# Storing the convolution's last input rows channel by channel, without transposes on TensorE

## The edit

The pieces TRU, the f32 identity `idf1` and the tile `cst` go. A new piece UH stands at step 7 of the groups 0, 4 and 8, directly behind that step: GpSimd waits for the eight parts of `uo`, halves them into `uh` (128 x 8 x 30 f32) in one operation, and stores `uh` as it lies, a channel to a partition. The outputs `c1p` and `c1s` take that order, the old state rows of the sample become an output of their own, and the host turns and joins them after the run. VectorE's write to `uo` now waits for GpSimd's halving of the group before, not for the transposes.

```diff
@@ work_order
-        if c == 3 and g > 0 and ends_sequence(g - 1):
-            out.extend([("TRU", g - 1, 0), ("TRU", g - 1, 1)])
+        if c == 7 and ends_sequence(g):
+            out.append(("UH", g, 0))
...
-    out.extend([("TRU", e, 0), ("TRU", e, 1), ("XT", e, 2), scaled_later.pop(0), ("XT", e, 3)])
+    out.extend([("XT", e, 2), scaled_later.pop(0), ("XT", e, 3)])
@@ build_program
-    c1p_d = dout("c1p", [2, 30, D])
+    c1p_d = dout("c1p", [2, 128, 8, 30])
-    c1s_d = dout("c1s", [30, D])
+    c1s_d = dout("c1s", [128, 8, NSAMPLE])
+    c1o_d = dout("c1o", [14, D])
-    idf1 = sb1("idf1", [128, 128], F32)
+    uh = sb1("uh", [128, 8, 30], F32)
-    cst = sb1("cst", [30, 1024], F32)
@@ tensor_program
-            elif kind == "TRU":
-                n_o = kept_rows(n)
-                at.wait_ge(uo_ready, 8 * (ENDS.index(n) + 1))
-                at.wait_ge(idf1_in, 16)
-                at.wait_ge(*free(*piece))
-                for cc in range(4):
-                    tr = pe.transpose(bank["pM"][0:n_o, cc * 128 : (cc + 1) * 128], uo[:, x * 4 + cc, 0:n_o], idf1[:, :])
-                tr.then_inc(full["pM"], 1)
@@ vector_program
-                    if n > 0:
-                        at.wait_ge(*complete("TRU", ENDS[ENDS.index(n) - 1], 1))
+                    at.wait_ge(uh_ready, ENDS.index(n))
                     dve.scalar_tensor_tensor(uo[:, x, 0:n_o], tb[:, x % 2, e - n_o : e], 1.0, bank["pB"][:, e - n_o : e], ALU.add, ALU.mult).then_inc(uo_ready, 1)
...
-            elif kind == "TRU":
-                n_o = kept_rows(n)
-                at.wait_ge(*complete(*piece))
-                at.wait_ge(c1_kept, 16 * ENDS.index(n))
-                dve.tensor_scalar(cst[0:n_o, x * 512 : (x + 1) * 512], bank["pM"][0:n_o, :], 0.5, None, ALU.mult).then_inc(out["pM"], 1)
@@ gpsimd_program
+            elif kind == "UH":
+                n_o = kept_rows(n)
+                k = ENDS.index(n)
+                at.wait_ge(uo_ready, 8 * (k + 1))
+                at.wait_ge(c1_kept, 16 * k)
+                pool.tensor_scalar(uh[:, :, 0:n_o], uo[:, :, 0:n_o], 0.5, None, ALU.mult).then_inc(uh_ready, 1)
+                at.wait_ge(uh_ready, k + 1)
+                pool.dma_start(out=c1s_d.ap() if n == 0 else c1p_d.ap()[k - 1], in_=uh[:, :, 0:n_o]).then_inc(c1_kept, 16)
@@ sync_program
-                sp.dma_start(out=c1s_d.ap()[0:14, :], in_=sc_d.ap()[16:30, :]).then_inc(c1s_kept, 16)
+                sp.dma_start(out=c1o_d.ap(), in_=sc_d.ap()[16:30, :]).then_inc(c1s_kept, 16)
...
-            elif kind == "TRU" and x == 1:
-                at.wait_ge(*copied("TRU", n, 0))
-                at.wait_ge(*copied("TRU", n, 1))
-                if n == 0:
-                    sp.dma_start(out=c1s_d.ap()[14:30, :], in_=cst[0:NSAMPLE, :]).then_inc(c1_kept, 16)
-                else:
-                    sp.dma_start(out=c1p_d.ap()[ENDS.index(n) - 1], in_=cst[:, :]).then_inc(c1_kept, 16)
@@ kernel (host)
-    c1p = cat("c1p")
+    c1p = f(cat("c1p").transpose(0, 3, 2, 1)).reshape(16, 30, 1024)
-    c1s = stk("c1s")
+    c1s = np.concatenate([stk("c1o"), f(stk("c1s").transpose(0, 3, 2, 1)).reshape(8, 16, 1024)], axis=1)
```

More of the change, by code:

```diff
@@ L393, in count_uses @@
             turn["T"] += 1
-        elif kind == "TRU":
-            use(piece, "pM")
     return table
@@ L602, in build_program @@
     cv_in = [sem("cv_in%d" % j) for j in range(4)]
-    fgb_in, idf1_in = sem("fgb_in"), sem("idf1_in")
+    fgb_in = sem("fgb_in")
     x_in = [sem("x_in%d" % j) for j in range(4)]
@@ L625, in build_program @@
     u4_in = [sem("u4_in%d" % j) for j in range(3)]
-    uo_ready = sem("uo_ready")
+    uo_ready, uh_ready = sem("uo_ready"), sem("uh_ready")
     mean2, std, inv_std, centered, normed, silu, c_ready = (sem(n) for n in ("mean2", "std", "inv_std", "centered", "normed", "silu", "c_ready"))
@@ L1466, in sync_program @@
                 layer0_done(at)
-                sp.dma_start(out=idf1[:, :], in_=cid_d.ap()).then_inc(idf1_in, 16)
                 sp.dma_start(out=fgb[:, :], in_=bcast_rows(fg_d, 1024)).then_inc(fgb_in, 16)
```

## The program it belongs to

```python
def _conv_layer(x, conv_state, norm_g, w_in, w_dw, b_dw, ln_g, ln_b, w_out):
    xn = _rmsnorm(x, norm_g)
    z = jnp.einsum('btd,de->bte', xn, w_in)
    a, b, g = jnp.split(z, [C_WIDTH, 2 * C_WIDTH], axis=-1)
    u = a * jax.nn.sigmoid(b)
    if conv_state is None:
        ctx = jnp.pad(u, ((0, 0), (CONV_WIDTH - 1, 0), (0, 0)))
    else:
        ctx = jnp.concatenate([conv_state.astype(u.dtype), u], axis=1)
    c = lax.conv_general_dilated(ctx, ...depthwise, 31 taps...) + b_dw
    c = jax.nn.silu(_layernorm(c, ln_g, ln_b)) * jax.nn.silu(g)
    y = x + jnp.einsum('btc,cd->btd', c, w_out)
    return y, ctx[:, -(CONV_WIDTH - 1):]
```

## Baseline

| | before |
|---|---|
| time, median of three runs | 1759.73 us |
| lowest run | 1758.30 us |
| profiled execution, first to last instruction, slowest core (core 6) | 1761.4 us |
| spans of the 8 cores | 1733.9 to 1761.4 us |
| TensorE (PE) busy | 1507.4 us, 86% |
| VectorE (DVE) / ScalarE (ACT) / GpSimd (POOL) busy | 51% / 51% / 33% |
| shares of the chain that ended last | PE 51%, DVE 14%, DMA 9%, issue 9%, ACT 6%, POOL 5% |
| DMA queue q1 (started by hardware) | 106,834 packets, 132.74 MB, 25.6% of 16 engines' span |
| DMA queue q0 (GpSimd's) | 22,608 packets, 39.01 MB, 11.4% of 16 engines' span |

### Profiler output for the unedited kernel

One profiled execution on the slowest core, in us unless ns is written; L12 is line 12 of the kernel. 1 busy time (PEld: TensorE's weight loads), 2 busy tenths in 40 slices (PEclk: granted clock), 3 DMA queues, 4 the chain that ended last, 5 costly groups with the idle time before them and its releaser, 6 DMA issues.

```text
span 1761.4 us, 39454 instructions; the slowest of 8 cores (1733.9 to 1761.4 us)
## 1 busy us (share of the span) xinstructions
PE 1507.4 (86%) x13286; PEld 896.1 (51%) x13476; DVE 904.3 (51%) x1808; ACT 902.2 (51%) x1852; POOL 577.5 (33%) x805
## 2 busy tenths in 40 slices
PE   2468899898999888999999766799999989999984
PEld 1234666666677545666777444344444444444431
DVE  1156666554645676666564430326365453636466
ACT  1134555667677445667777531435445343535352
POOL 2056555454444555555544440100101010110101
PEclk9679999999999999999999878999999999999998
DMA  7924422323221211221211233744544544554423
GB/s 135 181 61 75 76 77 67 84 67 97 56 73 38 73 55 55 73 73 38 73 49 50 80 72 71 191 111 135 156 133 141 158 148 132 147 147 135 156 73 146
DMA packets 129638, 174.27 MB, mean 99 GB/s; under 512 B 35106, under 2 KB 94806, under 8 KB 129442
## 3 DMA queue, kind: packets, MB, share of 16 engines
q1 hardware_dynamic: 106834, 132.74, 25.6%
q0 software_dynamic: 22608, 39.01, 11.4%
HBM read 133.77 MB, written 60.01 MB: 110 GB/s over the span
## 4 chain that ended last, share of the span: by engine, by line
PE 51%; DVE 14%; DMA 9%; issue 9%; ACT 6%; POOL 5%; SPq 4%; DVEq 1%; ACTq 0%; POOLq 0%; another core or an unknown queue 0%
PE pS L844 5%; PE pA L832 5%; PE pB L832 5%; PE pO L806 5%; PE pA L706 4%; DMA vo<-T 4%; PE pS L832 4%; PE pB L706 4%; PE pM L875 3%; PE pT L875 3%; PE pS L785 3%; SPq L1492 2%; PE pA L723 2%; DMA gd_scr<-gds 2%; DMA u_scr<-u 2%
## 5 line engine op out<-in xcount | busy, mean ns | idle before, releaser
L949 ACT ACTIVATE PT<-pS 128x512 bf16<-128x512 f32 (+2 forms) x390 | 214.0, 573 | 86.4 <-PE pS L785 85.4
L706 PE MATMUL pA<-w,xnT 128*128 128x512 bf16 x586 | 146.3, 389 | 20.3 <-DMA w<-w_in 15.8
L806 PE MATMUL pO<-VA,PT 128*128 128x130 bf16 x2176 | 146.1, 221 | 17.1 <-DVE T L1153 14.8
L706 PE MATMUL pB<-w,xnT 128*128 128x512 bf16 x588 | 145.4, 388 | 15.0 <-ACT T L931 11.3
L844 PE MATMUL pS<-U,cw 128*32 128x512 bf16 (+3 forms) x2560 | 128.1, 343 | 24.2 <-DMA U<-u_scr 15.8
L806 PEld LDWEIGHTS pO<-VA,PT 128*128 128x128 bf16 x2176 | 133.9, 99 | 24.6 <-issue 21.7
L949 ACT ACTIVATE PT<-pM 128x512 bf16<-128x512 f32 (+1 forms) x194 | 111.5, 575 | 59.4 <-PE pM L785 59.4
L785 PE MATMUL pS<-qT,KT 128*128 128x256 bf16 x726 | 132.2, 275 | 8.7 <-ACT PT L949 8.3
L1195 DVE SCALAR_TENSOR_TENSOR u<-tb,pB 128x512 bf16<-128x512 f32 (+2 forms) x72 | 45.3, 629 | 149.0 <-PE pB L832 123.4
L832 PE MATMUL pA<-XN,w1a 128*128 128x512 bf16 (+2 forms) x423 | 98.5, 379 | 8.9 <-ACT tb L975 4.4
L706 PEld LDWEIGHTS pA<-w,xnT 128*128 128x128 bf16 x640 | 61.8, 100 | 78.6 <-issue 23.8
(11 more groups left out here) (195 smaller groups left out, 3203.9 us busy)
## 6 DMA issues: line engine op xcount, KB each, us to landing
U<-u_scr SPq DMA_DIRECT2D x224, 135.0 KB, 3.0
x_scr<-xg SPq DMA_DIRECT2D x33, 512.0 KB, 2.6
x1n<-x_scr SPq DMA_DIRECT2D x33, 512.0 KB, 4.5
xg<-x SPq DMA_DIRECT2D x32, 512.0 KB, 3.8
xt<-x_scr POOLq DMA_DIRECT2D x32, 512.0 KB, 5.6
y<-xt SPq DMA_DIRECT2D x32, 512.0 KB, 2.7
ko<-T SPq DMA_DIRECT2D x32, 256.0 KB, 4.3
vo<-T SPq DMA_DIRECT2D x32, 256.0 KB, 4.4
```

The lines of the kernel that those rows point to most:

```text
L706: mm = pe.matmul(bank[b][:, :], input_of(piece[1])[:, dt, :], w0[:, j, dt, :], start=dt == 0, stop=dt == 7)
L806: mm = pe.matmul(bank[b][0:w, c * 130 : (c + 1) * 130], PT[:, p, k, o : o + w], values[:, key_slot(n, j), x, :], start=q == 0 and k == 0 a ...
L949: act.activation(out=PT[:, p % NPT, k, 0:e], in_=bank[b][:, 0:e], func=AF.Exp, scale=0.125).then_inc(out[b], 1)
```

## Measured

Run time went down by 0.68%.

| | before | after |
|---|---|---|
| median (runs) | 1760.64 us (5) | 1746.95 us (5) |
| lowest run | 1758.30 us | 1741.65 us |
| ratio, 95% interval | | 0.9932 [0.9911, 0.9953] |
| profiled execution, spans of the 8 cores | 1733.9 to 1761.4 us | 1723.6 to 1743.7 us |

A forecast was written before the change was run, and what follows sets the result against it. TensorE was taken to run without a gap through the second layer, except at three turnings: 9.2 + 7.9 + 3.3 = 20.4 us. With 3 to 5 given back, 16 us remain: 1744 us, between 1734 and 1756.

The forecast's parts named there:

- The cause: At the three places turning old last rows, TensorE loses time to order, not work, waiting for VectorE's copy; 20.4 us together.
- The place in group 5: Second turning of old last rows: 4.57 us wait, 6.4 us with transposes and issue, about 1.5 more for matmuls; 7.9 us.
- The place in group 1: First turning: 8.35 us of transposes and wait, VectorE held behind layer-norm statistics, about 0.8 more for slower matmuls; 9.2 us.
- the part given back: At the first turning, 3 to 5 us not gained: ScalarE and VectorE late behind an x1 load, DMA busy.
- The end: Kernel's end: chain from last gated product through two copies and four transposes to output projection, 3.3 us to gain.
- The step that failed: GpSimd's scaling by 0.5 and three stores were claimed to have no reader and lie off the path; no cost counted.
- The way to a slower kernel: Sample's row store, 1,024 pieces of 64 bytes, holds DMA engines 4 us, delaying convolution reloads: 1766 us; over 2% slower 0.02.

## Review

### Why the forecast held, and where its terms missed

The forecast was 1744 us, with 16 us to be gained; measured were 1746.95 us, 13.7 less than before.

**The cause: right.** It was said that TensorE lost its time to order and not to work: it stood for VectorE's copy of the first half out of the one bank that both halves of the transposes used. With the second half in a bank of its own, and every transpose, copy and store kept, the kernel took 1743.34 us, 0.9921 of the time before; the changed kernel takes 0.9932. With only a wait put back into the changed kernel at the two places in the middle of layer 1 (in the groups 1 and 5), their stages went from 41.7 to 46.3 us and from 44.0 to 49.6 us, against 46.9 and 51.2 before. So the main cause of the gain is that TensorE no longer waits on the shared bank, and not that the work is gone: eight f32 transposes cost TensorE 1.08 us when nothing stops them.

**The place in group 5: right in kind and nearly in size.** 7.9 us were counted (a wait of 4.57, transposes and issue, and 1.5 for matmuls at a fallen clock); the stage lost 7.2. TensorE had no other wait of size there (0.9 us idle in all after, on the mean of the cores). VectorE was held by the layer norm's statistics, as was said: 2.18 us, by ScalarE's part of them.

**The place in group 1: the amount right, its reasons only in part.** 9.2 us were counted and 3 to 5 of them given back; the stage lost 5.2, so 4.0 were given back (2.9 by the 40.6 us that the stage took in another execution with this place unaltered). The 3 to 5 were an estimate added up from no row, so that they held is in part luck. Two readings failed. VectorE was not held there by the statistics of the layer norm, which took 0.30 us: it stood 5.49 us (5.49 to 7.05 on the eight cores) ahead of an operation on x1, the layer's input, that a late load held up. And TensorE did not run without a gap there: from step 0 of group 1 to step 0 of group 2 it was idle for 13.6 us before, of which 4.7 were for ScalarE and 2.6 for the reload of U, the convolution's input, from DRAM. The reason named for the part given back was that ScalarE and VectorE are late behind a load of x1, with a busy DMA beside. TensorE's wait for ScalarE did grow, from 4.7 to 6.9 us. But with two of those loads issued some steps earlier it fell to 1.6 us and the stage did not get shorter: the wait for the reload of U rose from 3.1 to 8.3 us, and TensorE's idle time stayed at 10.2. So with x1 early, the way of `u` through DRAM and back sets the pace there. Why it is so slow stays open; whether the weight loads that run beside it are the reason was not tried.

**The end: a term mis-sized.** 3.3 us were counted for the transposes and copies between the last gated product of the norm and the output projection. That product's own 0.68 us and 0.24 us of issue lie in between and stay: 3.35 us became 0.92, so the term was 2.4. A product's start in the chain was taken for its end.

**The step that failed: "GpSimd's scaling by 0.5 and its three stores have no reader and lie off the path."** They have no reader, but they have successors. With scaling and store placed behind the last step, GpSimd stood 27.39 us for the last `u`, and two loads of 512 KB behind them in its order, issued some 27 and 20 us ahead of that `u` before, went out 2.3 us after it. They met the last reload of U, which landed in 7.1 us where it took 2.9, and on seven of eight cores TensorE stood 1.45 to 2.41 us ahead of the last convolution, where every core had stood 0.98. The stage from the last `u` to the end went from 73.4 to 71.8 us; with only the order on GpSimd changed, loads first, it took 70.2 in one execution. Two other runs with the order of the change took 71.1 and 70.9, so 0.6 to 1.5 us of the gain was lost there. The Trainium skill says in "PSUM — Partial Sum Buffer", Engine vs sequencer instructions, that the queues of ScalarE, VectorE and GpSimd are strict FIFO. The 27.39 us agree, as the two loads behind that wait went out before the last `u` once they stood ahead of it. The Trainium skill also says in "Trainium Kernel Development and Optimization", Key Constraints, that DMAs issued from the SP, ACT and POOL queues run on the same 16 engines and interleave. The landing of U, 7.1 us beside the loads and 2.9 without, agrees.

**The way to a slower kernel did not come about.** It was that the sample's store of 1,024 pieces of 64 bytes would crowd the DMA engines, up to 1766 us. In the trace that store is 16 packets of 4,096 bytes, and all three stores added 128 packets to GpSimd's queue. The steps around it (step 0 of group 0 to step 3 of group 1) took 70.9 us before and after. The price per packet came from the profile's page, but the number of packets was read off the shape of the tile, not off any row.

### What to carry to other kernels

When two pieces in a row share a bank that another engine empties in its own order, price the wait, not the work: a second bank gave as much here as taking the work away. On the engine that takes over such a piece, look at what stands behind it in that engine's order, transfers above all, and put what waits for the newest data last. Where two transfers come late side by side, as the loads of x1 and the reload of U did here, moving one of them forward only renames the wait.

### What was not expected of the hardware

The eight cores run the same program on data of the same size, and yet reach the first step of layer 1 at 1012.5 to 1037.1 us before and 1017.3 to 1037.5 after, and it is another core that is last (6, then 5). From step 5.3 to step 6.0 the same cores agree within 0.5 us before and 0.1 us after. The spread of layer 0 is larger than the whole gain and decides which core sets the time; the gain of 14 us in layer 1 shows in the time as an interval of 0.5 to 0.9%.

A store whose runs lie 64 bytes long in SBUF and one after the other in DRAM left as packets of 4,096 bytes, and one with runs of 960 bytes as packets of 2,880 and 4,800 bytes.
